# First pooling block of a fused transformer layer computed in parts of K, with loads of rows and scale weights in turn

### What is the reference?

```python
mod_lat = silu(c) @ w_ada + b_ada            # shift, scale, gate (mixer); the same (FFN)
hx = rmsnorm(x, norm_mix) * (1 + sc_m) + sh_m
p_x, q_x, k_x, v_x = split(hx @ w_in)        # 1024 pooling, 1024 q, 256 k, 256 v columns
...                                          # attention and pooling mixer, w_out, SwiGLU, final norm
```

### What was edited?

The first block is computed in three parts of K for tiles 0 to 11: steps 0 to 7, 8 to 11, and 12 to 15. The first part is copied from PSUM to float32 buffers in SBUF by ScalarE; the second is added to it by VectorE; the third is added and stored as bfloat16 by VectorE. Tiles 12 to 15 stay in PSUM. Loads are asked for in the order rows 0 to 3, scale chunk 0, rows 4 to 7, the weights of the first block, scale chunk 1, rows 8 to 11, scale chunk 2, rows 12 to 15, scale chunk 3, with the work on them in the same order. The weights of the second block lie in another buffer (wlate). The four shift chunks are computed behind tiles 4, 8, 11 and 14 of the second block, and the rows are modulated chunk by chunk.

```diff
--- before.py
+++ after.py
@@ -276,7 +276,10 @@
         wring = [buf(O_CP + i * 16384, [128, 16, 512], BF16) for i in range(2)]
         xt = [buf(O_QT + i * 8192, [128, D], F32) for i in range(2)] + [buf(O_GB + 8192 + i * 8192, [128, D], F32) for i in range(2)]
-        ashift = [buf(kT.off, [128, 16, 512], BF16), buf(O_QT + 16384, [128, 16, 512], BF16)]
+        wlate = buf(kT.off, [128, 16, 512], BF16)
+        ashift = [buf(O_QT + 16384, [128, 16, 512], BF16), wring[1]]
+        part = [buf(U[0].off + (t + 1) * 2048, [128, 512], F32) for t in range(7)] + [buf(O_GB + i * 2048, [128, 512], F32) for i in range(4)] + [buf(wlate.end, [128, 512], F32)]
+        assert part[11].end <= V.end
         xn = [buf(O_QT + 16384 + i * 4096, [128, D], BF16) for i in range(4)] + [buf(U[1].off + i * 4096, [128, D], BF16) for i in range(4)]
         hxc = buf(O_QT, [128, 16, 256], BF16)
-        def modulate(g):
+        def modulate(g, cs=(0, 1, 2, 3)):
 
             a = 0 if g < 4 else 1
-            for j in range(16):
+            for j in [4 * c + i for c in cs for i in range(4)]:
...
-        def inproj(slot, t, b, kcs=range(16), ctx=False):
+        def inproj(slot, t, b, kcs=range(16), ctx=False, first=0, last=15):
             src, t = (hxc, t) if ctx else (HX[t // 4], t % 4)
-            s.op("pe", [lambda e, kc=kc: e.matmul(bank(b), lhsT=src.ap[:, kc, t * 128:(t + 1) * 128], rhs=slot.ap[:, kc, :], start=(kc == 0), stop=(kc == 15)) for kc in kcs],
+            s.op("pe", [lambda e, kc=kc: e.matmul(bank(b), lhsT=src.ap[:, kc, t * 128:(t + 1) * 128], rhs=slot.ap[:, kc, :], start=(kc == first), stop=(kc == last)) for kc in kcs],
...
-        ascale = [wring[1], HX[2], HX[3], ashift[0]]
+        ascale = [HX[2], HX[3], wlate, wring[1]]
+
+        def scale_chunk(c):
+            for piece in wada_mods(4 + c, ascale[c], 7):
+                piece()
+            for a in range(2):
+                s.op("dve", lambda e, a=a: e.scalar_tensor_tensor(out=ABv[:, a, 4 * c:4 * c + 4], in0=modsb[:, 16 + 4 * c:20 + 4 * c, a], scalar=1.0, in1=vecs[:, 4 * c:4 * c + 4],
+                                                                  op0=ALU.add, op1=ALU.mult),
+                     reads=[("mod", 4 + c), "vecs"], writes=[("AB%d" % a, c)])
+            scale_win(wring[0], range(4 * c, 4 * c + 4))
+
+        def u_part(t, b, c):
+
+            p_ = part[t]
+            if c == 1:
+                s.op("act", lambda e: e.activation(out=p_.ap, in_=bank(b), func=AF.Copy), reads=[ps(b)], writes=[p_.k()])
+            elif c == 2:
+                s.op("dve", lambda e: e.tensor_tensor(out=p_.ap, in0=bank(b), in1=p_.ap, op=ALU.add), reads=[ps(b), p_.k()], writes=[p_.k()])
+            else:
+                s.op("dve", lambda e: e.tensor_tensor(out=U[0].ap[:, t, :], in0=bank(b), in1=p_.ap, op=ALU.add), reads=[ps(b), p_.k()], writes=[U[0].k(t)])
         for k in range(4):
             x_load(k)
         wada_load(4, ascale[0], "g_a0")
@@ -427,31 +450,57 @@
             x_rows(k)
             x_load(k + 4)
         win_load(0, 0)
-        for c in range(1, 4):
-            wada_load(4 + c, ascale[c], "g_a%d" % c)
+        wada_load(5, ascale[1], "g_a1")
         for jp in range(8):
             x_turn(0, jp)
         for k in range(4, 8):
             x_rows(k)
-
-
-        KT = 7
-        for c in range(4):
-            for piece in wada_mods(4 + c, ascale[c], 7):
-                piece()
-            for a in range(2):
-                s.op("dve", lambda e, a=a, c=c: e.scalar_tensor_tensor(out=ABv[:, a, 4 * c:4 * c + 4], in0=modsb[:, 16 + 4 * c:20 + 4 * c, a], scalar=1.0, in1=vecs[:, 4 * c:4 * c + 4],
-                                                                       op0=ALU.add, op1=ALU.mult),
-                     reads=[("mod", 4 + c), "vecs"], writes=[("AB%d" % a, c)])
-            scale_win(wring[0], range(4 * c, 4 * c + 4))
-            if c == 0:
-                for jp in range(8):
-                    x_turn(1, jp)
-            for t in range(KT):
-                inproj(wring[0], t, t, range(4 * c, 4 * c + 4))
-        for t in range(KT):
-            u_out(0, t, t)
+        wada_load(6, ascale[2], "g_a2")
+        scale_chunk(0)
+        for jp in range(8):
+            x_turn(1, jp)
+        for t in range(7):
+            inproj(wring[0], t, t, range(0, 4), last=7)
+        scale_chunk(1)
+        for t in range(7):
+            inproj(wring[0], t, t, range(4, 8), last=7)
+            u_part(t, t, 1)
+        inproj(wring[0], 7, 0, range(8), last=7)
+        u_part(7, 0, 1)
+        for k in range(8, 12):
+            x_rows(k)
+            x_load(k + 4)
+        wada_load(7, ascale[3], "g_a3")
+        for jp in range(8):
+            x_turn(2, jp)
+        for t in range(8, 12):
+            inproj(wring[0], t, t % 4, range(8), last=7)
+            u_part(t, t % 4, 1)
+        scale_chunk(2)
+        s.dma("pool", wlate.ap, win_d[1], "g_w1", writes=[wlate.k()])
+        for t in range(12):
+            inproj(wring[0], t, t % 7, range(8, 12), first=8, last=11)
+            u_part(t, t % 7, 2)
+        for k in range(12, 16):
+            x_rows(k)
+        for k in (16, 17):
+            x_load(k)
+        for jp in range(8):
+            x_turn(3, jp)
+        for t in range(12, 16):
+            inproj(wring[0], t, t % 4, range(12))
+        scale_chunk(3)
+        wada_load(0, ashift[0], "g_a0")
+        for t in range(12):
+            inproj(wring[0], t, 4 + t % 3, range(12, 16), first=12)
+            u_part(t, 4 + t % 3, 3)
+        s.dma("pool", rope.ap, rope_d, "g_rope", writes=[rope.k()])
+        wada_load(1, ashift[1], "g_a1")
+        for t in range(12, 16):
+            inproj(wring[0], t, t % 4, range(12, 16))
+            u_out(0, t, t % 4)
+        scale_win(wlate, range(16))
...
         def shift_chunk(c):
             for piece in wada_mods(c, ashift[c % 2], 7):
                 piece()
-        for k in range(8, 12):
-            x_rows(k)
-            x_load(k + 4)
-            if k == 11:
-                win_load(1, 1)
-        for t in range(KT, 16):
-            g, tt = t // 4, t % 4
-            if tt == 0:
-                for c in range(4):
-                    inproj(wring[0], t, t % 4, range(4 * c, 4 * c + 4))
-            else:
-                inproj(wring[0], t, t % 4)
-            u_out(0, t, t % 4)
-            if t == 7:
-                for jp in range(8):
-                    x_turn(2, jp)
-            if t in (8, 9):
-                x_rows(2 * t - 4)
-                x_rows(2 * t - 3)
-            if t in (10, 11):
-                for jp in range(4):
-                    x_turn(3, 4 * (t - 10) + jp)
-            if t == 9:
-                for k in (16, 17):
-                    x_load(k)
-                s.dma("pool", rope.ap, rope_d, "g_rope", writes=[rope.k()])
-                wada_load(0, ashift[0], "g_a3")
-            if t == 12:
-                wada_load(1, ashift[1], "g_a2")
-            if g == 3:
-                scale_win(wring[1], range(4 * tt, 4 * tt + 4))
+            if c < 2:
+                wada_load(2 + c, ashift[c], "g_a%d" % c)
+
         for t in range(16):
             if t == 0:
                 for c in range(4):
-                    inproj(wring[1], t, t % 4, range(4 * c, 4 * c + 4))
+                    inproj(wlate, t, t % 4, range(4 * c, 4 * c + 4))
             else:
-                inproj(wring[1], t, t % 4)
+                inproj(wlate, t, t % 4)
             u_out(1, t, t % 4)
             if t == 0:
                 x_rows(16)
@@ -507,23 +527,23 @@
             if 1 <= t < 5:
                 x_turn(4, 2 * t - 2)
                 x_turn(4, 2 * t - 1)
-            if t in (1, 3, 6, 9):
-                c = (1, 3, 6, 9).index(t)
+            if t == 1:
+                win_load(4, 0)
+            if t in (4, 8, 11, 14):
+                c = (4, 8, 11, 14).index(t)
                 shift_chunk(c)
-                if c < 2:
-                    wada_load(2 + c, ashift[c], "g_a%d" % (3 - c))
-                if c == 1:
-                    win_load(4, 0)
-            if t == 9:
-                s.op("dve", lambda e: e.memset(V.ap[:, :, :, 128:130], 1.0), writes=[V.k()])
-                modulate(0)
-            if t == 10:
-                modulate(4)
-            if t == 11:
-                modulate(1)
-            if t == 13:
-                modulate(2)
+                if t < 14:
+                    modulate(0, (c,))
+                if t == 11:
+                    modulate(1, (0, 1, 2))
+                    modulate(4, (0, 1, 2))
+                if t == 14:
+                    modulate(0, (3,))
+                    modulate(1, (3,))
+                    modulate(2)
         modulate(3)
+        modulate(4, (3,))
+        s.op("dve", lambda e: e.memset(V.ap[:, :, :, 128:130], 1.0), writes=[V.k()])
         win_load(2, 1)
```

### What does the profiler show before the change?

One profiled execution on the slowest core, in us unless ns is written; L12 is line 12 of the kernel. 1 busy time (PEld: TensorE's weight loads), 2 busy tenths in 40 slices (PEclk: granted clock), 3 DMA queues, 4 the chain that ended last, 5 costly groups with the idle time before them and its releaser, 6 DMA issues.

```text
span 2870.6 us, 39884 instructions; the slowest of 8 cores (2861.3 to 2870.6 us)
## 1 busy us (share of the span) xinstructions
PE 2721.8 (95%) x15444; PEld 1342.7 (47%) x15444; DVE 1058.6 (37%) x1692; ACT 721.6 (25%) x1235; POOL 167.5 (6%) x279
## 2 busy tenths in 40 slices
PE   2799989999999999999999999799999999999996
PEld 2454446666544444444444444344444444444442
DVE  2327667876242042033124116441151142033026
ACT  3323678888433000000000012142000000000012
POOL 1002320000000000000000000000000000000000
PEclk7799999999999999999999999899999999999998
DMA  9892127876543544535535448943246237228314
GB/s 216 200 180 41 30 76 250 275 255 216 123 67 66 79 75 76 80 69 83 78 68 87 79 87 175 233 74 66 49 75 108 40 68 124 51 41 138 64 35 143
DMA packets 56090, 311.29 MB, mean 108 GB/s; under 512 B 5184, under 2 KB 5728, under 8 KB 26720
## 3 DMA queue, kind: packets, MB, share of 16 engines
q0 software_dynamic: 40496, 205.71, 41.2%
q1 hardware_dynamic: 15408, 103.02, 10.7%
HBM read 475.58 MB, written 16.79 MB: 172 GB/s over the span
## 4 chain that ended last, share of the span: by engine, by line
PE 86%; DMA 5%; DVE 4%; issue 3%; ACT 2%; POOL 0%; DVEq 0%; ACTq 0%; SPq 0%; POOLq 0%; another core or an unknown queue 0%
PE ps L945 42%; PE ps L958 19%; PE ps L407 9%; PE ps L901 5%; PE ps L705 4%; PE ps L691 4%; DMA arena<-wada 2%; DMA out<-arena 1%; DMA arena<-x 1%; ACT arena L361 1%; DMA arena<-wd 1%; DVE arena L632 1%; DVE arena L712 1%; DVE arena L882 1%; PE ps L376 0%
## 5 line engine op out<-in xcount | busy, mean ns | idle before, releaser
L945 PE MATMUL ps<-arena 128*128 128x512 bf16 x5632 | 1219.8, 379 | 2.1 <-DVE arena L929 2.1
L945 PEld LDWEIGHTS ps<-arena 128*128 128x128 bf16 x5632 | 551.0, 98 | 665.8 <-issue 4.6
L958 PE MATMUL ps<-arena 128*128 128x512 bf16 x2816 | 610.9, 380 | 2.2 <-DMA arena<-wd 2.2
L954 DVE TENSOR_TENSOR arena<-ps,arena 128x512 bf16<-128x512 f32 x176 | 121.7, 692 | 1070.3 <-PE ps L945 1062.0
L953 ACT ACTIVATE arena<-ps 128x512 f32<-128x512 f32 x176 | 105.2, 598 | 1522.3 <-PE ps L945 1522.2
L958 PEld LDWEIGHTS ps<-arena 128*128 128x128 bf16 x2816 | 276.0, 98 | 335.8 <-issue 5.0
L882 DVE TENSOR_TENSOR arena<-ps,arena 128x512 f32<-128x512 f32 x320 | 220.9, 690 | 298.1 <-PE ps L958 216.0
L407 PE MATMUL ps<-arena 128*128 128x512 bf16 x1312 | 301.5, 388 | 5.8 <-DVE arena L393 5.8
L694 ACT ACTIVATE arena<-ps 128x1024 bf16<-128x1024 f32 x288 | 276.2, 1021 | 46.7 <-PE ps L691 43.7
L883 DVE TENSOR_TENSOR arena<-arena 128x512 f32<-128x512 f32 x320 | 221.6, 692 | 65.2 <-DMA arena<-x 31.8
L901 PE MATMUL ps<-arena 128*128 128x512 bf16 x1024 | 226.1, 383 | 16.0 <-DVE arena L882 16.0
(11 more groups left out here) (85 smaller groups left out, 989.7 us busy)
## 6 DMA issues: line engine op xcount, KB each, us to landing
arena<-wgu POOLq DMA_DIRECT2D x88, 1024.0 KB, 10.2
arena<-wadat SPq DMA_DIRECT2D x64, 1024.0 KB, 6.8
arena<-wd POOLq DMA_DIRECT2D x30, 1408.0 KB, 12.0
arena<-x POOLq DMA_DIRECT2D x16, 1024.0 KB, 18.0
arena<-wada POOLq DMA_DIRECT2D x8, 2048.0 KB, 31.7
arena<-x SPq DMA_DIRECT2D x16, 1024.0 KB, 10.3
arena<-wo POOLq DMA_DIRECT2D x16, 1024.0 KB, 19.5
out<-arena SPq DMA_DIRECT2D x15, 1024.0 KB, 5.8
```

The lines of the kernel that those rows point to most:

```text
L945: s.op("pe", [lambda e, kc=kc, g_=g_, b=b: e.matmul(bank(b), lhsT=slot.at(g_ * 2048 + kc * 128, 128), rhs=cat_ap(kc, *cr), start=(kc == 0) ...
L954: s.op("dve", lambda e: e.tensor_tensor(out=actT.ap[:, fl, ar[0]:ar[1]], in0=bank(ub_), in1=sgb.ap, op=ALU.mult), reads=[ps(ub_), sgb.k()] ...
L958: s.op("pe", [lambda e, fl=fl: e.matmul(bank(b), lhsT=actT.ap[:, fl, t * 128:(t + 1) * 128], rhs=slot.at(fl * 512, 512), start=(fl == 0), ...
```

### How fast was the old version?

| | before |
|---|---|
| time, median of 3 runs | 2872.1 us (2870.88 to 2872.99) |
| profiled execution | 2872.13 us |
| its span, slowest core | 2870.6 us (cores: 2861.3 to 2870.6) |
| TensorE matmul busy | 2721.8 us (95%) |
| VectorE busy | 1058.6 us (37%) |
| ScalarE busy | 721.6 us (25%) |
| share of the chain that ended last, by engine | PE 86%, DMA 5%, DVE 4% |

### What did the forecast say?

The prediction took the kernel's start, up to about 234 us, to decide: first block ending at 155 instead of about 162 us, plus 6 us less wait for context rows, together about 13 us, giving 2859 us (2846 to 2872).

### Did it help?

About level: a run takes 0.41% more time than it did.

The changed kernel took 2884.2 us in the median of its six fast runs; three runs in which cores of a die had a lower clock are left out here and in all that follows. Compared with the kernel before on the same chip, the ratio is 1.0041 (95% interval 1.0029 to 1.0052): 11.8 us slower (8.3 to 14.9 us).

A forecast was written before the change was run, and what follows sets the result against it.

The forecast's parts named there:

- the wait for context rows: Between first and second block: TensorE held from 169.0 to 176 us; early loads should shrink this by 6 us.
- Partial products fill the waits: First block: partial products keep TensorE fed between row and scale-chunk loads, so the block ends at 155 us.
- TensorE's work (67 us): First block after 72 us: 228 matmuls 49 us, two transpose sets 13 us, three chunks 5 us, at full clock.
- 16 us for low clock and waits: First block: some 16 us allowed for low clock and new VectorE waits, the sums' cost included.
- The landing estimate: First block loads: rows 8 to 11 at 84 us, third chunk 96, rows 12 to 15 at 108, last chunk 120.
- The old block's end: First block of the kernel before: ends at about 162 us, 169 less two tiles of 3.5 us.
- What was put at nothing: Behind the start, up to about 234 us: TensorE stays full through the projections, and the change leaves that alone.
- The way to the other side that was named: Sums delay rows 12 to 15, then shift chunks hold TensorE in the second block; 20 us lost, about 2880 us; slower 0.12.
- the 0.69 us that was put on them: VectorE, first block: 24 sums at about 0.69 us each, beside TensorE, their cost counted in the 16 us.

### Why was the prediction wrong?

The forecast was 13 us faster, 2859 us; the kernel became 11.8 us slower (ratio 1.0041). Of these 24.8 us, the first block explains about 10 (forecast to end 7 us earlier, it ended 2.8 us later), the wait for context rows 6 (forecast to go, it stayed), and the second block and the block of k and v 6.4 (forecast unchanged, 1.9 and 4.5 us longer). The remaining 2 to 3 us lie behind the projections and are not explained.

- **The main cause.** The change put the normalization of rows 8 to 15 behind the copies and sums of partial products, in the order of ScalarE and VectorE. These copies and sums wait for TensorE, and TensorE's next work, the transposes, waits for the rows. With only the rows moved ahead of the copies and among the sums, TensorE's order and all work unchanged, the ratio fell from 1.0041 to 0.9997, which is 12.6 us, and the first block ended 10.8 us earlier. This is why the first block missed its forecast. It is not by itself why the kernel is slower than the one before, which waited for its rows too (16.1 us, against 22.0 with the change, on every core): there the places where the blocks meet, further down, took the larger part. Taking away either of the two causes alone brings the time back to about that of the kernel before. The Trainium skill, in "PSUM — Partial Sum Buffer", section "Engine vs sequencer instructions", says that the queues of ScalarE and VectorE are strictly first in, first out. The trace agrees: ScalarE idled 12.03 us for the first copy and took up the squares only behind the eighth.

- **"Partial products fill the waits", a first block that ends at 155 us.** This step failed. The forecast summed TensorE's work (67 us) and the landing times, and set 16 us for low clock and waits. Work that is ready in total does not fill a wait if the engine that prepares it comes to it late: 11.5 us were lost before the transposes of rows 8 to 11 and 7.0 before those of rows 12 to 15, and the block ended at 166.3 us in the median of the cores, after 163.5 before. The landing estimate was good (rows 8 to 11 at 84 us; 83 in the kernel with the rows ahead), so the loads were not the reason. With the rows ahead of the copies and among the sums the block ended at 155.5 us, where the forecast had it; TensorE then still waited up to 4.0 us for copies and 3.7 to 4.4 us for sums.

- **The old block's end.** The old first block's end was put at 162 us, by taking two tiles off the 169 us at which the context rows were thought to stop TensorE. The squares of the context rows start behind tile 0 of the second block, not behind tile 1, so one tile was to be taken off: 165.6 us on the core that was read. The possible gain was larger than I counted, and it still did not come.

- **"The wait for context rows shrinks by 6 us, since their loads come early."** It did not shrink. The squares of the context rows stand behind the copy of tile 0 of the second block in both kernels, 169.6 us before and 177.1 after. TensorE idled 3.5 us in both, not 7, because tile 1 ran meanwhile. So 6 us were not there to be won, and an earlier load does nothing for an instruction that is held by its place in the order.

- **What was put at nothing.** The prediction took the rest of the second block and what follows as left alone. This failed too. The change scales the second weight block only after the whole first block, where the old kernel scaled it during its last four tiles; and its last shift chunk comes behind tile 14 of the second block instead of tile 9, with 44 modulations left behind it. TensorE waits 2.0 us before the second block and 2.6 us at the start of the k and v block, and on the core that was read the tile behind each wait took 5.32 and 5.15 instead of 3.45 us. The second block took 70.4 instead of 68.5 us, the block of k and v 68.2 instead of 63.7 us. Scaling between the last tiles and modulating earlier, with the rows' waits left at 22.0 us, brought them to 67.7 and 63.7 us and the ratio to 1.0006, about 10 us less than the change as it was; 7.2 us of this are seen in the two blocks. The two edits of that run were not tried apart, but the two waits that they took away stand at different places.

- **The way to the other side that was named.** The prediction named, as the strongest way to a slower kernel, that VectorE's sums delay rows 12 to 15 and the shift chunks then hold TensorE. The first half came, 7.0 us; no wait for a shift chunk appears in the changed kernel between 72 and 262 us. The larger wait stood on ScalarE, where the copies held rows 8 to 11.

- **What was right.** The sums took the 0.69 us that was put on them. And the rearrangement is not slow in itself: with the rows moved, the scaling and modulation done earlier, and the same copies, sums and chunk order, the kernel ran at 0.9970 of the kernel before (0.9958 to 0.9982), 8.6 us faster.

### What carries over to other kernels?

When work is interleaved to fill TensorE's waits, follow each engine that prepares its next operands, in that engine's own order: ask what stands before the preparation, and whether that waits for TensorE. Copies and sums out of PSUM that nobody needs at once belong behind the preparation of the next operands, or between its pieces; here TensorE still waited some 4 us for each of the two, but the block ended 10.8 us earlier. When a block is moved earlier, look too at what the old order did quietly during its last tiles, here the scaling and the modulation.

### What was not expected of the hardware?

A short idle spell could be followed by slow matmuls, so that a wait cost more than its length. Behind the wait of 2.6 us at the start of the k and v block the next 16 matmuls of the changed kernel took 5.15 instead of 3.45 us. Stretches of 20 us of the changed kernel (length, busy and count per engine, granted clock, DMA share, GB/s):

```profile
220.00:240.00 20.00, 20.00 (x208) 10.80 (x207) 12.89 (x39) 1.57 (x3) 2.76 (x7) 1.00 0.37 73
240.00:260.00 20.00, 17.42 (x76) 7.61 (x75) 17.64 (x55) 4.78 (x17) 3.42 (x8) 0.92 0.54 100
```

The granted clock is 1.00 in the first stretch and 0.92 in the one with the wait. Seven of the eight cores show it so. On core 6 the same wait, 2.58 us, left the clock at 1.00 and the tile at its usual length:

```profile
240.00:260.00 20.00, 17.42 (x83) 7.74 (x81) 17.65 (x54) 4.78 (x18) 3.42 (x8) 1.00 0.54 94
```

Nor does the length of the wait alone tell: behind the 3.5 us wait for context rows the next tile took 3.62 us in the changed kernel and 4.94 us in the kernel before, on the cores that were read. What decides between the two is not shown here. With the scaling and the modulation done earlier there is no such wait, and the granted clock of the stretch from 240 to 260 us is 1.00 on the core that was read.
